# Latent output projection and the last third of the feed-forward outputs chunk by chunk, with weights loaded for each chunk

## The diff under test

In both latent blocks the output projection runs all eight tiles of a chunk before the next chunk's, and so does the last third of the feed-forward's outputs ("fo" with ci 2); each chunk loads and splits the weights again. The rest of the feed-forward is a `Group`: at each step the chunk that is furthest behind and whose norm is done goes on, at most 5 tiles ahead of the last. The transposes of the attention's output ("of") move from a function of their own into the sequence: the first chunk's stand before its projection, the others' beside it, and two output tiles begin with features 3 to 7 before features 0 to 2 are turned. In this stretch weights are split up to 3 tiles ahead instead of 1. A norm's steps start 2.0 us after its chunk's last tile in the model, where it was 0.8.

```diff
     def tm(self, c):
         return self.TM[:, c, 0:self.chunks[c][1]]
-    def ends(self, c):
+    def ends(self, c, ci=None):
+        if ci == 2 and self.tag[0] == "g":
+            return True, True
         return c == 0, c == len(self.chunks) - 1
...
+class Group:
+    def __init__(self, tiles, chunks, lead, gate):
+        self.tiles, self.chunks, self.lead, self.gate = tiles, chunks, lead, gate
+        self.at = {c: 0 for c in chunks}
+    def due(self, ready):
+        low = min(self.at.values())
+        for c in sorted(self.chunks, key=lambda c: (self.at[c], c)):
+            i = self.at[c]
+            if i < len(self.tiles) and i - low < self.lead and ready(self.gate(c)):
+                self.at[c] += 1
+                k, x, nk = self.tiles[i]
+                return (*k, x, c), 0.345 * nk, None
+        return None
+    def done(self):
+        return min(self.at.values()) == len(self.tiles)
 def woven(items, chains):
     t, pos, out = 0.0, 0, []
     at = [x[2] if x[1] is None else None for x in chains]
     todo = [list(x[0]) for x in chains]
+    def ready(j):
+        return j is None or (not todo[j] and at[j] is not None and at[j] <= t)
     while pos < len(items) or any(todo):
         due = [j for j in range(len(chains)) if todo[j] and at[j] is not None and at[j] <= t]
         if due:
...
             t += took
             at[j] = t + later
             continue
-        gate = items[pos][2] if pos < len(items) else None
-        if pos < len(items) and (gate is None or (not todo[gate] and at[gate] is not None and at[gate] <= t)):
-            out.append(items[pos][0])
-            t += items[pos][1]
-            for j, x in enumerate(chains):
-                if x[1] == pos:
-                    at[j] = t + x[2]
-            pos += 1
+        x = items[pos] if pos < len(items) else None
+        if isinstance(x, Group):
+            if x.done():
+                pos += 1
+                continue
+            x = x.due(ready)
+        elif x is not None:
+            if ready(x[2]):
+                pos += 1
+            else:
+                x = None
+        if x is not None:
+            out.append(x[0])
+            t += x[1]
+            for j, c in enumerate(chains):
+                if c[1] == x[0]:
+                    at[j] = t + c[2]
             continue
         t = min(at[j] for j in range(len(chains)) if at[j] is not None and at[j] > t)
     return out
...
     f, b, c_, d = p.ffns[f"g{l}"], p.norms[f"b{l}"], p.norms[f"c{l}"], p.norms[f"d{l}"]
     nc = len(f.chunks)
-    lag = 2 if nc == 3 else 4
-    items = [(("open", "top", p.fence(f"att{l}")), 0, None)]
-    items += [(("oo", l, m, c), 2.8, None) for m, c in lagged(range(8), nc, lag)]
-    ends = [last_of(items, "oo", c, l) for c in range(nc)]
-    items += ffn_items(f, lag, lambda c: c)
-    ends += [last_of(items, "fo", c, f) for c in range(nc)]
-    chains = [(chain([b, c_], c), ends[c], 0.8) for c in range(nc)]
-    items.append((("close", "top"), 0, None))
+    ci = 1 if l == 0 else 0
+    order = [3, 4, 5, 6, 7, 0, 1, 2]
+    items = [("open", "top", p.fence(f"att{l}")), ("ahead", 3)] + [("of", l, ci, k) for k in order[:5]]
+    items += [("early", l, m, 0) for m in (0, 1)] + [("of", l, ci, k) for k in order[5:]]
+    for m in range(8):
+        items.append(("oo", l, m, 0))
+        if l == 0:
+            items.append(("of", l, 0, order[m]))
+    items = [(x, 2.8 if x[0] == "oo" else 0.5, None) for x in items]
+    items += [(("oo", l, m, c), 2.8, None) for c in range(1, nc) for m in range(8)]
+    tiles = []
+    for n, (j0, nj) in enumerate(CH):
+        for j in range(j0, j0 + nj):
+            tiles += [(("fa", f), j, 8), (("fb", f), j, 8)]
+        if n < 2:
+            tiles += [(("fo", f), (n, m), nj) for m in range(8)]
+    items.append(Group(tiles, range(nc), 5, lambda c: c))
+    items += [(("fo", f, (2, m), c), 2.4, None) for c in range(nc) for m in range(8)]
+    items += [(("ahead", AHEAD), 0, None), (("close", "top"), 0, None)]
+    chains = [(chain([b, c_], c), ("oo", l, 7, c), 2.0) for c in range(nc)]
+    ends = [("fo", f, (2, 7), c) for c in range(nc)]
     if l == 0:
         a = p.norms["a1"]
         items.append((("open", "latent", [(p.mm, ("fo", "g0", 2, 7, 2))]), 0, None))
         items += projection_items(1, lambda c: 3 + c)
-        chains += [(chain([d, a], c), ends[nc + c], 0.8) for c in range(nc)]
+        chains += [(chain([d, a], c), ends[c], 2.0) for c in range(nc)]
         return woven(items, chains)
-    chains += [(chain([d], c), ends[nc + c], 0.8) for c in range(nc)]
+    chains += [(chain([d], c), ends[c], 2.0) for c in range(nc)]
     return woven(items, chains)
...
+        self.look = AHEAD
...
-        while self.next < len(order) and self.next <= self.used + AHEAD:
+        while self.next < len(order) and self.next <= self.used + self.look:
...
         for s in steps:
-            self.step(*s)
+            if s[0] == "ahead":
+                self.look = s[1]
+            else:
...
+        elif what == "of":
+            l, ci, f = a
+            tiles = range(4) if ci == 0 else (4, 5)
+            self.features(p.OT, tiles, (f,), ("of", l, ci), lambda f: (p.dve, ("of", l, ci, f)),
+                          lambda f: [(p.scaled_by(f)[0], ("scaled", l, tiles[-1], p.scaled_by(f)[1]))])
+        elif what == "early":
+            l, m, c = a
+            self.output_item(l, m, c, range(3, 8))
         elif what == "oo":
             l, m, c = a
-            at = p.norms[f"b{l}"].chunks[c]
-            ci = 1 if at[0] == 528 else 0
-            self.tile_item("w2_o", (l, m), 8, p.O, 16, at, ("oo", l, m, c), (p.dve, ("ores", l, m, at[0])), c == 0,
-                           c == len(p.norms[f"b{l}"].chunks) - 1,
-                           (lambda k: [(p.dve, ("of", l, ci, k))]) if m == 0 else None, 3)
+            self.output_item(l, m, c, range(3) if c == 0 and m < 2 else (3, 4, 5, 6, 7, 0, 1, 2))
...
+    def output_item(self, l, m, c, ks):
+        p, e = self.p, self.e
+        chunks = p.norms[f"b{l}"].chunks
+        c0, n = chunks[c]
+        key, ci = ("oo", l, m, c), 1 if c0 == 528 else 0
+        if 3 in ks:
+            self.tile["w2_o", m] = self.get("w2_o", (l, m), 1024)
+            e.wait_ge(*p.lo.of(self.tile["w2_o", m]))
+            self.take(key, (p.dve, ("ores", l, m, c0)))
+        u = self.tile["w2_o", m]
+        wh, wl = p.w(u, 1024)
+        a = c0 - 16
+        for k in ks:
+            e.wait_ge(*p.dve.of(("of", l, ci, k)))
+            t = self.mm3(p.psb(p.bank(key), n), wh[:, k * 128:k * 128 + 128], wl[:, k * 128:k * 128 + 128],
+                         p.O[0][:, k, a:a + n], p.O[1][:, k, a:a + n], k == 3, k == 2)
+        if 2 in ks:
+            t.then_inc(*p.mm.did(key, ("w", u)))
+            self.finished(u)
...
-    def output(self, l):
-        p = self.p
-        for ci in (1, 0) if l == 0 else (0,):
-            tiles = range(4) if ci == 0 else (4, 5)
-            self.features(p.OT, tiles, (3, 4, 5, 6, 7, 0, 1, 2), ("of", l, ci), lambda f: (p.dve, ("of", l, ci, f)),
-                          lambda f: [(p.scaled_by(f)[0], ("scaled", l, tiles[-1], p.scaled_by(f)[1]))])
     def program(self, e):
         self.begin(e)
         p = self.p
...
-            self.output(l)
...
+            self.begin_tile("w2_o", (l, m), 1024, True)
+            self.end_tile("w2_o", (l, m), True)
...
+    def output_high(self, l, ci, f):
+        p, e = self.p, self.e
+        c0, n = QS[l][ci]
+        e.wait_ge(*p.mm.of(("of", l, ci, f)))
+        o, src = p.O[0][:, f, c0 - 16:c0 - 16 + n], p.psb(p.bank(("of", l, ci, f)), n)
+        if n == 512 and f not in (3, 4):
+            o, src = by_rows(o), by_columns(src)
+        e.activation(o, src, ACT.Copy, scale=p.vec(f"gout{l}", f)).then_inc(*p.act.did(("of_high", l, ci, f)))
```

More of the change, by code:

```diff
@@ L658, in last_of @@
 def last_of(items, kind, c, n):
-    return max(i for i, x in enumerate(items) if x[0][0] == kind and x[0][-1] == c and (n is None or x[0][1] is n))
+    return items[max(i for i, x in enumerate(items) if x[0][0] == kind and x[0][-1] == c and (n is None or x[0][1] is n))][0]
 def first_sequence(p):
@@ L957, in run @@
         for s in steps:
-            self.step(*s)
+            if s[0] == "ahead":
+                self.look = s[1]
+            else:
+                self.step(*s)
 class TensorE(Engine):
@@ L1106, in step @@
             self.tile_item(f"{f.tag}_out{ci}", (m,), nj, f.Hs, f.off, f.chunks[c], ("fo", f.tag, ci, m, c),
-                           (p.dve, ("res", f.tag, ci, m, f.chunks[c][0])), *f.ends(c),
+                           (p.dve, ("res", f.tag, ci, m, f.chunks[c][0])), *f.ends(c, ci),
                            (lambda k: [(p.pool, ("hid", f.tag, j0 + k, c))]) if m == 0 else None)
@@ L1546, in step @@
             f, (ci, m), c = a
-            first, last = f.ends(c)
+            first, last = f.ends(c, ci)
```

(21 more changed lines are left out.)

## What the kernel has to compute

```python
for l in range(2):
    need_ctx_out = l < 1
    y, yc = mixing_sublayer(h, hc, ...)      # ends in merge_groups(...) @ w_o
    x = layer_norm(ALPHA * x + g1 * y) * ln1_g[l] + ln1_b[l]
    x = layer_norm(ALPHA * x + g2 * swiglu_2(modulate(x, sh2, sc2), w_ffn_in[l], w_ffn_out[l])) * ln2_g[l] + ln2_b[l]
    if need_ctx_out:
        # the same two lines for ctx, with yc and the context's gates
def modulate(x, shift, scale):
    return layer_norm(x) * (1 + scale) + shift
def swiglu_2(h, w_in, w_out):
    a, b = h @ w_in[:, :D_FF_2], h @ w_in[:, D_FF_2:]
    return (jax.nn.silu(a) * b) @ w_out
```

## Baseline

| what | value |
| --- | --- |
| time, median of 3 runs | 3528.16 us (3526.67 to 3535.23) |
| time of the profiled execution | 3530.48 us |
| span of the profiled execution | 3528.7 us |
| busy: TensorE (PE) | 3249.0 us, 92% |
| busy: VectorE (DVE) | 1612.4 us, 46% |
| busy: ScalarE (ACT) | 1312.3 us, 37% |
| busy: GpSimd (POOL) | 474.1 us, 13% |
| moved by DMA | 289.41 MB, mean 82 GB/s |

### Profiler output for the unedited kernel

How to read it: one execution, slowest core, us unless ns; L and a number is a source line. 1 busy time by engine, 2 the same in 40 slices (tenths; PEclk the granted TensorE clock), 3 DMA queues, 4 the chain that set the end, 5 groups by cost and what they waited for, 6 DMA issues and landing times. The chain is left out here.

```text
span 3528.7 us, 59365 instructions
## 1 busy us (share of the span) xinstructions
PE 3249.0 (92%) x24552; PEld 3023.1 (86%) x24552; DVE 1612.4 (46%) x2706; ACT 1312.3 (37%) x2337; POOL 474.1 (13%) x466
## 2 busy tenths in 40 slices
PE   6999999999899999998989959999995999779997
PEld 5999987877688899997889849999993889679996
DVE  3666543447634466663346442222225446433233
ACT  3222322347623322234358362121215448342223
POOL 1010110146400111010014001010100114010100
PEclk9999999999999999998999979999997999889998
DMA  3444422111023244431102102111110202112221
GB/s 138 168 164 169 139 79 67 54 61 43 24 88 102 93 153 167 178 138 56 50 10 74 49 18 66 61 59 62 63 58 19 75 28 75 48 66 90 88 96 46
DMA packets 83465, 289.41 MB, mean 82 GB/s; under 512 B 9280, under 2 KB 13632, under 8 KB 83072
## 3 DMA queue, kind: packets, MB, share of 16 engines
q1 hardware_dynamic: 79824, 272.47, 22.9%
q0 software_dynamic: 2944, 12.63, 1.1%
q10 hardware_dynamic: 432, 0.52, 0.0%
HBM read 277.98 MB, written 2.10 MB: 79 GB/s over the span
## 5 line engine op out<-in xcount | busy, mean ns | idle before, releaser
L2083 DVE TENSOR_TENSOR r_Wbasel<-r_Wf,r_Wbaseh 128x1024 fp32r<-128x1024 f32 (+1 forms) x269 | 336.4, 1252 | 606.8 <-ACT r_Wbaseh L1511 606.6
L1511 ACT ACTIVATE r_Wbaseh<-r_Wf 128x1024 fp32r<-128x1024 f32 (+1 forms) x269 | 279.7, 1042 | 512.0 <-PE PS L1001 405.4
L999 PE MATMUL PS<-r_X2h,r_Wbaseh 128*128 128x256 f32 (+1 forms) x1328 | 409.8, 309 | 9.6 <-DVE r_X2l L2227 5.5
L999 PE MATMUL PS<-r_X1h,r_Wbaseh 128*128 128x264 f32 (+2 forms) x1216 | 392.9, 323 | 17.2 <-DVE r_Wbasel L2083 10.9
L1001 PE MATMUL PS<-r_X2h,r_Wbasel 128*128 128x256 f32 (+1 forms) x1328 | 401.1, 302 | 0.0
L1000 PE MATMUL PS<-r_X2l,r_Wbaseh 128*128 128x256 f32 (+1 forms) x1328 | 399.1, 301 | 0.0
L1000 PE MATMUL PS<-r_X1l,r_Wbaseh 128*128 128x264 f32 (+2 forms) x1216 | 379.9, 312 | 0.0
L1001 PE MATMUL PS<-r_X1h,r_Wbasel 128*128 128x264 f32 (+2 forms) x1216 | 379.1, 312 | 0.0
L999 PEld LDWEIGHTS PS<-r_X2h,r_Wbaseh 128*128 128x128 f32 x1328 | 256.6, 193 | 24.5 <-ACT r_XC L1657 5.6
L2083 DVE TENSOR_TENSOR r_Wtopl<-r_Wf,r_Wtoph 128x1024 fp32r<-128x1024 f32 (+1 forms) x140 | 171.0, 1221 | 224.4 <-ACT r_Wtoph L1511 224.1
L1000 PEld LDWEIGHTS PS<-r_X2l,r_Wbaseh 128*128 128x128 f32 x1328 | 258.5, 195 | 11.4 <-issue 2.6
(11 more groups left out here) (369 smaller groups left out, 8733.6 us busy)
## 6 DMA issues: line engine op xcount, KB each, us to landing
r_Wf<-in_wmod SPq DMA_DIRECT2D x96, 512.0 KB, 3.5
r_Wf<-in_f_in SPq DMA_DIRECT2D x88, 512.0 KB, 4.3
r_Wf<-in_g_in SPq DMA_DIRECT2D x88, 512.0 KB, 3.4
r_Wf<-in_f_out SPq DMA_DIRECT2D x32, 448.0 KB, 4.2
r_Wf<-in_g_out SPq DMA_DIRECT2D x32, 448.0 KB, 3.2
r_Wf<-in_f_out SPq DMA_DIRECT2D x16, 512.0 KB, 4.3
r_Wf<-in_w_o SPq DMA_DIRECT2D x16, 512.0 KB, 4.5
r_Wf<-in_g_out SPq DMA_DIRECT2D x16, 512.0 KB, 3.4
```

Source lines behind the costliest of these rows:

```text
L999: self.e.matmul(o, wh, xh, start=first, stop=False)
L1511: e.activation(p.w(i, cols)[0], p.Wf[:, i % NW, 0:cols], ACT.Copy).then_inc(*p.hi.did(i))
L2083: e.tensor_tensor(l, p.Wf[:, i % NW, 0:cols], h.bitcast(F32), ALU.subtract).then_inc(*p.lo.did(i))
```

## On the chip

The kernel needs nearly the same time, 0.33% less.

The changed kernel took 3518.22 us (median of 6 runs, 3517.38 to 3523.18), the kernel before 3529.86 us (median of its 6 runs up to then): ratio 0.9967, 95% interval 0.9955 to 0.9980. It is faster by 11.6 us, where 65 were forecast.

What follows compares the result with a forecast made beforehand. The prediction took TensorE to bound the kernel almost everywhere. Savings of 28, 20, 18, about 9 and perhaps 3 us made 78, less 10 to 15 lost: net about 65 us, so 3463 us, between 3438 and 3498.

Steps and rivals of the forecast that it cites:

- two chained norms are some 34 us: Estimate for two norms in sequence, from one norm's 15.3 us at the kernel's end, last mean's second step to last scaling.
- only the last chunk's norms stay open: After the change each chunk's norms run beside the next chunk's tiles (22.9 us a chunk), leaving just the last chunk's uncovered.
- Ten leading tiles fill the wait: After the first output projection, ten tiles of the two other chunks (28.6 us) fill the 34 us; 12 us idle, saving 28.
- six tiles: Before the next projections, behind the feed-forward, six tiles (17 us) fill the norms' wait; 18 to 22 us idle, saving 20.
- 3 for the transposes: Overlapping the transposes with the first projection was to give perhaps 3 us.
- 20 became 3: The 20: us to be saved before the next projections, behind the first block's feed-forward, where TensorE idled 42 us.
- 18 became 4: The 18: us to be saved after the second projection, with five leading tiles (14.3 us) and 20 us left idle.
- About 9 saved: At the kernel's end the last chunk's mean need not wait behind the other chunk's scaling, saving about 9 us.
- TensorE should lose 10 to 15 us: Cost of late weights and late norms, from 48 more weight tiles loaded and split, 1.04 us each on ScalarE.
- The extreme that I named: ScalarE becomes the limit: 48 tiles each hold TensorE up 1.9 us, 91 us lost, about 3541 us; chance of slower 0.04.

## Afterwards

### Why the prediction was wrong, and where it was right

The forecast was 3463 us (3438 to 3498), 65 us under before. Measured: 3518.2 us, 11.6 us under the kernel before (3529.9 us). The direction was right.

The main cause: the last chunk's two norms aren't through 34 us after its last output tile, but after 77.4 us in block 0, 64.5 behind block 0's feed-forward and 58.9 in block 1, nearly as late as before the change (79.2, 68.1 and 58.6). The tiles of other chunks that run meanwhile don't fill that, and the kernel before already ran most of them there. TensorE still idles for 31, 30 and 25 us in these stretches, where it idled for 38, 38 and 32. Of these 22 us less, 4 us are left in the time of the stretches around them, as other parts of the stretches became longer.

The gain that did come is the last third of the feed-forward's: with that part alone the kernel took 3516.0 us against 3527.8 before (ratio 0.9970, 0.9959 to 0.9982). The output projection chunk by chunk and the leading tiles (tiles of other chunks that run before the last chunk's norms are through) together brought nothing that can be told from zero.

- **The step that failed first: "two chained norms are some 34 us", and "only the last chunk's norms stay open".** I worked the 34 us out of the 15.3 us of one norm at the kernel's end, where nothing else runs. In the middle the last chunk's two norms took 59 to 77 us, because the other chunks' norms are still open: in block 0 the pairs of norms end 43 and 38 us apart, where a chunk's tiles take 22.9 us. ScalarE and VectorE work through one order, and three things stand in it. The other chunks' norms: without the first norm of the other chunks the stretch fell by 21.6 us in block 0 and 10.4 in block 1, and the kernel took 3488.0 us. The leading tiles: with 12 of the 15 behind output projections moved away it fell by 15.7 and 8.5 us. The splits of the reloaded weights: without them it fell by 6.3 and 4.1 us. Each was taken away alone, and no run took away all three. In mere arithmetic the three leave 34 us of the 77 and 36 of the 59, about the estimate.

  The last chunk's own length in the crowd was also measured: without its first norm the stretch fell by 25.4 and 26.7 us, for one norm. The trace shows the start of the delay in block 0: the last chunk's last output tile was done at 2040.9 us, and VectorE added it to the residual at 2056.1, behind splits that waited for ScalarE, which was scaling another chunk.

  The Trainium skill, page "TensorE: Matmul & The Clock Gate", section "Architectural detail: the array is 16× 32×32, not 1× 128×128", says that ScalarE and VectorE take their instructions strictly in order. The trace agrees: the last chunk's last additions, whose tiles were done, ran only behind the splits ahead of them, 15 us late.

- **"Ten leading tiles fill the wait", 28 us to be saved in block 0.** The ten tiles did run in the wait. But the kernel before already ran 7.4 tiles there (177 matmuls of 24 each), and 3.5 and 3 at the other two transitions, where the changed kernel runs 4 and 5. I counted idle time before as if nothing led, and then all leading tiles as gain. Behind the feed-forward I also counted six tiles where the order has four. And a leading tile isn't free: with those 12 moved behind the norms, 34 us of matmuls, the kernel took 3526.6 us, only 8 us more. In block 0 the last output tile also ended 6 us later after the attention (96.0 against 89.8 us); 50 small matmuls for the first chunks' norms now run ahead of it. Stretch by stretch 28 (and 3 for the transposes) became a loss of 3, 20 became 3, 18 became 4. The 4 in block 1 don't come from earlier norms (58.6 and 58.9 us). There TensorE in the kernel before went on only 5 us behind the last norm, with a weight tile that was split late; the changed kernel, which splits further ahead, has no such wait. That this is what gave the 4 us is a reading of the trace that no run tests alone.

- **"About 9 saved" at the end was right:** 8.5 us, from 27.8 to 19.3 us behind the last output tile. The last chunk's mean no longer waits behind the other chunk's scaling; the longest wait of TensorE in that stretch went from 8.4 to 2.5 us.

- **"TensorE should lose 10 to 15 us" to the reloaded weights was too small by about half.** With the 48 further loads and splits taken away the kernel took 3490.4 us, 28 us less, of which 23 us lie in the stretches that they touch. Some 7 us of it was TensorE waiting for a weight (2.6 us in block 0's transition and 4.2 behind block 0's feed-forward). Another 3 us was a gap in the last third of block 0's feed-forward. The rest goes, as far as the traces tell, to norms and residuals that stand later in the queues; how much went to the loads and how much to the splits isn't told apart. The extreme that I named, each tile holding TensorE up by 1.9 us and so 91 us lost, was far off: 23 to 28 us over 48 tiles is 0.5 to 0.6 us each.

What stays open: how the stretch of 59 us in block 1 splits exactly, since the single removals may overlap; which part of the 28 us belongs to the output projection and which to the feed-forward's last third; and whether an order made with measured instead of modelled latencies would keep the leads without the delay. None of these was tried.

### What to carry to other kernels

Work that fills a wait helps less than it is long where the chain that ends the wait passes through the same in-order queues: here 34 us of it were worth 8 to 12. Ask for each chain step which instructions stand ahead of it there; don't take its latency from a place in the trace where it runs alone. And before counting filler as gain, count what the old order already ran in that wait, and try each half of a change alone: here one half alone had the whole gain, 12 us, and what the other won and lost came to nothing.

### What the runs showed of the hardware

After a wait the first matmuls are slow. In block 1 of the changed kernel, right after a wait of 7.9 us, and later in a stretch without gaps:

```profile
3086.00:3089.00 3.00, 2.90 (x12) 2.63 (x12) 0.78 (x2) 2.48 (x5) 1.18 (x1) 0.50 0.00 0
...
3103.00:3108.00 5.00, 5.00 (x44) 5.00 (x43) 2.30 (x3) 2.81 (x4) 0.74 (x1) 1.00 0.26 97
```

12 matmuls took 2.9 us at a granted clock of 0.50 (1.2 GHz), 44 took 5.0 us at 1.00 (2.4 GHz). A leading tile in the middle of waits thus fills more time than its 2.86 us while doing no more work.

Each switch of ScalarE between silu and the logarithm that starts a root loads a table. Leading tiles force such loads in the middle of the last chunk's norms: behind block 0's output projection there are 6 in the changed kernel, 4 in the kernel before, and none where only two tiles lead. In block 1 of the changed kernel:

```profile
3097.67 1.28 ACT L1743 ACT_TABLE_LOAD   x1
3098.96 0.39 ACT L1743 ACTIVATE r_TM<-PS 128x256 f32<-128x256 f32 x1
...
3113.19 1.28 ACT L1700 ACT_TABLE_LOAD   x1
3114.48 0.47 ACT L1707 ACTIVATE r_RS<-PS,r_V 128x256 f32<-128x256 f32 x1
```

The load takes 1.28 us and the next activation starts 0.01 us behind it. The Trainium skill, page "ScalarE: Activation LUTs", section "What ACT_TABLE_LOAD costs", states about 1283 ns for the load, which the trace matches, and a drain of about 1380 ns with it. In this trace no such time stands between the load and the activation behind it; ahead of the second load the engine was idle for 0.04 us after an activation that ended at 3113.15. Nor does it stand ahead of the first, 0.02 us behind a split that ended at 3097.65. The measurement decides: 1.3 us a switch here.
